# Experts with narrow placement and four row buffers, a three-threshold search, and the final norm inside the last expert

**Profile.** One profiled execution on the slowest core, in us unless ns is written; L12 is line 12 of the kernel. 1 busy time (PEld: TensorE's weight loads), 2 busy tenths in 40 slices (PEclk: granted clock), 3 DMA queues, 4 the chain that ended last, 5 costly groups with the idle time before them and its releaser, 6 DMA issues.

```text
span 4827.1 us, 58389 instructions; the slowest of 8 cores (4794.5 to 4827.1 us)
## 1 busy us (share of the span) xinstructions
PE 3537.1 (73%) x18652; PEld 1626.2 (34%) x18652; DVE 1889.3 (39%) x3295; ACT 1674.8 (35%) x2527; POOL 802.1 (17%) x673
## 2 busy tenths in 40 slices
PE   4555445339887787597778755999998999999980
PEld 2212111114444444243434332333333333333440
DVE  4356566624777676001333334222222222222213
ACT  5476767711677678232121210111111111111103
POOL 0011111011223221001232320111111111111111
PEclk8767666669899898798888866999999999999995
DMA  9300001042322222655242334788788888888858
GB/s 212 71 15 15 15 15 29 9 107 94 75 71 66 66 73 61 123 95 178 90 157 80 122 79 88 133 150 145 135 149 149 137 141 150 148 146 151 145 89 291
DMA packets 338352, 513.95 MB, mean 106 GB/s; under 512 B 142222, under 2 KB 189968, under 8 KB 333456
## 3 DMA queue, kind: packets, MB, share of 16 engines
q0 software_dynamic: 198160, 328.23, 38.5%
q1 hardware_dynamic: 139906, 181.99, 12.1%
HBM read 621.59 MB, written 124.52 MB: 155 GB/s over the span
## 4 chain that ended last, share of the span: by engine, by line
PE 53%; DMA 12%; DVE 11%; ACT 11%; issue 7%; POOL 3%; DVEq 0%; POOLq 0%; ACTq 0%; SPq 0%
PE psum L1603 10%; PE psum L1609 9%; DMA out<-YE,idxi 6%; PE psum L1624 5%; PE psum L1115 5%; PE psum L1240 4%; PE psum L829 3%; PE psum L1405 3%; PE psum L846 2%; DVE EB L1045 2%; PE psum L475 2%; PE psum L467 2%; PE psum L1228 2%; DVE I L610 1%; ACT I L523 1%
## 5 line engine op out<-in xcount | busy, mean ns | idle before, releaser
L1624 PE MATMUL psum<-WD,HT 128*128 128x512 bf16 x2048 | 480.9, 399 | 92.3 <-DVE YE L1677 89.7
L1603 PE MATMUL psum<-XT,WG 128*128 128x512 bf16 x2048 | 501.6, 389 | 14.9 <-DVE XT L1658 14.9
L1609 PE MATMUL psum<-XT,WU 128*128 128x512 bf16 x2048 | 485.0, 380 | 0.0
L1668 DVE TENSOR_TENSOR HT<-psum,SGx 128x512 bf16<-128x512 f32 x256 | 177.1, 692 | 754.9 <-PE psum L1609 749.3
L1645 ACT ACTIVATE SGx<-psum 128x512 f32<-128x512 f32 x256 | 152.9, 597 | 875.0 <-PE psum L1603 857.6
L829 PE MATMUL psum<-xnT,wq 128*128 128x512 bf16 (+1 forms) x1088 | 298.8, 403 | 103.6 <-DMA wq<-w_in 103.6
L484 PE MATMUL psum<-XCB,wg 128*128 128x512 bf16 (+1 forms) x288 | 142.2, 537 | 308.7 <-ACT XCB L542 147.6
L961 ACT ACTIVATE EB<-psum 128x1024 bf16<-128x1024 f32 (+4 forms) x384 | 309.7, 826 | 93.4 <-PE psum L869 52.9
L1624 PEld LDWEIGHTS psum<-WD,HT 128*128 128x128 bf16 x2048 | 206.1, 102 | 360.5 <-issue 145.5
L1603 PEld LDWEIGHTS psum<-XT,WG 128*128 128x128 bf16 x2048 | 185.2, 99 | 306.6 <-issue 125.1
L1609 PEld LDWEIGHTS psum<-XT,WU 128*128 128x128 bf16 x2048 | 201.3, 98 | 244.9 <-issue 5.9
(11 more groups left out here) (183 smaller groups left out, 5438.1 us busy)
## 6 DMA issues: line engine op xcount, KB each, us to landing
WG<-w_exp_gate POOLq DMA_DIRECT2D x32, 2048.0 KB, 14.7
WU<-w_exp_up POOLq DMA_DIRECT2D x32, 2048.0 KB, 24.5
WD<-w_exp_down POOLq DMA_DIRECT2D x32, 2048.0 KB, 28.3
VK<-V_s SPq DMA_DIRECT2D x64, 432.0 KB, 4.4
xin<-x SPq DMA_DIRECT2D x32, 512.0 KB, 8.1
sg_s<-SGB SPq DMA_DIRECT2D x16, 1024.0 KB, 6.1
xt<-x SPq DMA_DIRECT2D x32, 512.0 KB, 4.9
out<-x POOLq DMA_DIRECT2D x32, 512.0 KB, 6.1
```

The source lines that it names most:

```text
L1603: m = e.matmul(banks[2 + u % 2], lhsT=WG[n % 2][:, k, f % 8 * 128:(f % 8 + 1) * 128], rhs=XT[ex % 2][:, k, :], start=(k == 0), stop=(k == 7))
L1609: m = e.matmul(banks[4 + u % 2], lhsT=WU[n % 2][:, k, f % 8 * 128:(f % 8 + 1) * 128], rhs=XT[ex % 2][:, k, :], start=(k == 0), stop=(k == 7))
L1624: m = e.matmul(banks[6 + hf], lhsT=HTv[:, f, s_ * 128:(s_ + 1) * 128], rhs=WD[(ex * 2 + f // 8) % 3][:, f % 8, hf * 512:(hf + 1) * 512], s ...
L1668: e.tensor_tensor(out=HTv[:, f, :], in0=banks[4 + u % 2], in1=SGx[u % 2], op=ALU.mult).then_inc(*up("HT", "HT", u))
```

**Timings so far.**

| what | value |
|---|---|
| median time of 3 runs | 4831.31 us |
| profiled execution, span of its slowest core | 4827.1 us |
| spans of the 8 cores | 4794.5 to 4827.1 us |
| PE busy, share of span | 3537.1 us, 73% |
| DVE busy | 1889.3 us, 39% |
| ACT busy | 1674.8 us, 35% |
| routing stage, about | 2865 to 2976 us of the span |
| expert stage, about | 2976 to 4718 us |
| final norm, about | 4722 to 4827 us |

**Computes.**

```python
D_MODEL, BATCH, SEQ, N_EXPERTS, D_EXPERT, EC_CAPACITY = 1024, 8, 4096, 16, 2048, 2

def rms_norm(x):
    return x * lax.rsqrt(jnp.mean(x * x, axis=-1, keepdims=True) + EPS)

def expert_choice_moe(xn, w_router, w_gate, w_up, w_down):
    B, N, _ = xn.shape
    cap = EC_CAPACITY * N // N_EXPERTS                  # 512 tokens per expert
    aff = jax.nn.softmax(jnp.einsum('bnd,de->bne', xn, w_router), axis=-1)
    g, idx = lax.top_k(aff.transpose(0, 2, 1), cap)     # each expert picks its tokens
    xe = xn[bidx, idx]
    hid = jax.nn.silu(jnp.einsum('becd,edf->becf', xe, w_gate)) * jnp.einsum('becd,edf->becf', xe, w_up)
    ye = jnp.einsum('becf,efd->becd', hid, w_down) * g[..., None]
    return jnp.zeros_like(xn).at[bidx, idx].add(ye)

xn2 = modulate(rms_norm(x), sh2, sc2)
x = x + g2 * expert_choice_moe(xn2, w_router[0], w_exp_gate[0], w_exp_up[0], w_exp_down[0])
return rms_norm(x) * final_norm
```

**Modification.**

- Placement: the slot number of a token is split in a part below 128 (LO) and a quarter (HI, one of four). The one-hot matrix PM has 128 columns and is now the stationary operand; the moving one has 4 x 5 columns, index and affinity times the quarter's mark. The second, combining product is gone. Only expert 0 is placed in the routing stage; expert ex + 1 is placed during expert ex, three tiles per block.
- Experts: four YE buffers, four halves of WD, one XE and one XT; the transposes for the next expert stand between the down products; scatters of one expert no longer wait for each other; the order of weight loads and gather on the queue is changed. Rows accumulate in an internal tensor acc.
- Search: 13 rounds with three thresholds each, two counted on DVE and one by a sum of signs on ACT. Building the columns moves to GpSimd.
- Final norm: during expert 15 all 32 tiles, as they are after expert 14, are loaded into freed weight space, normed and stored to out. The 512 rows of expert 15 are gathered, added to its result, normed apart, and written over their rows of out at the end. The reciprocal root is computed on DVE by three Newton steps.
- Many semaphores take shared names, which changes no wait.

```diff
-        idxf = mem.low("idxf", 64)
+        WD = [mem.top("WD%d" % i, 8 * 1024, BF16).rearrange("p (f n) -> p f n", f=8) for i in range(4)]
+        wd_slot1, wd_slot0 = mem.hi + 2 * 16384, mem.hi + 3 * 16384
+        wg_slot0, wu_slot0 = SB1 - 16384, SB1 - 3 * 16384
...
-            if n >= 3:
-                e.wait_ge(*at("d_mm", (n - 3) // 2, 3, 1))
-            e.dma_start(out=WD[n % 3], in_=wd_d[ex].rearrange("(f p) n -> p f n", p=128)[:, half * 8:(half + 1) * 8, :]).then_inc(*dma("WD%d" % (n % 3), "WD", n))
+            if n >= 4:
+                e.wait_ge(*at("d_mm", (n - 4) // 2, 3, 1))
+            e.dma_start(out=WD[n % 4], in_=wd_d[ex].rearrange("(f p) n -> p f n", p=128)[:, half * 8:(half + 1) * 8, :]).then_inc(*dma("WD%d" % (n % 4), "WD", n))
+
+        def dve_columns(e, ex):
+            if ex >= 2:
+                e.wait_ge(*at("place", (ex - 1) * 32 - 1))
+            e.tensor_tensor(out=RC[ex % 2].rearrange("p (t h c) -> p t h c", t=32, h=4),
+                            in0=HIv[:, :, ex, :].unsqueeze(3).to_broadcast([128, 32, 4, 5]),
+                            in1=colsv[:, :, ex, :].unsqueeze(2).to_broadcast([128, 32, 4, 5]),
+                            op=ALU.mult).then_inc(*up("RC", "RC", ex))
 
         def dve_place(e, ex, ti):
             n = ex * 32 + ti
             if n >= 6:
                 e.wait_ge(*at("place", n - 6))
-            e.tensor_scalar(out=PM[n % 6], in0=iot, scalar1=codeTv[:, ti, ex:ex + 1], scalar2=None,
+            e.tensor_scalar(out=PM[n % 6], in0=iot, scalar1=LOv[:, ti, ex:ex + 1], scalar2=None,
                             op0=ALU.is_equal).then_inc(*up("PM", "PM", n))
 
         def pe_place(e, ex, ti):
             n = ex * 32 + ti
             e.wait_ge(*at("PM", n))
             if ti == 0:
-                pe_take(e, 0, ("RS", ex))
-            e.matmul(banks[0][0:5, :], lhsT=colsv[:, ti, ex, :], rhs=PM[n % 6], start=(ti == 0),
+                e.wait_ge(*at("RC", ex))
+                pe_take(e, 1, ("PL", ex))
+            e.matmul(banks[1][:, 0:20], lhsT=PM[n % 6], rhs=RC[ex % 2][:, ti * 20:(ti + 1) * 20], start=(ti == 0),
                      stop=(ti == 31)).then_inc(*up("place", "place", n))
...
+            e.wait_ge(*at("A8"))
+            for it in range(ROUNDS):
+                e.wait_ge(*at("mid", it))
+                e.activation(out=JS, in_=A8, func=AF.Sign, bias=mid8[:, 2:3], scale=-1.0,
+                             accum_out=cnt8[:, 2:3]).then_inc(*up("signs", "signs", it))
...
-            for it in range(25):
-                wk = 2.0 ** (-(it + 1))
+            for it in range(ROUNDS):
+                wk = 4.0 ** (-(it + 1))
                 if it >= 1:
                     e.wait_ge(*at("lo", it - 1))
-                e.tensor_scalar(out=mid8, in0=lo8, scalar1=wk, scalar2=None, op0=ALU.add).then_inc(*up("dve_search", "mid", it))
+                e.tensor_scalar(out=mid8, in0=k3[:, 0:3], scalar1=wk, scalar2=lo8, op0=ALU.mult,
+                                op1=ALU.add).then_inc(*up("dve_search", "mid", it))
                 e.wait_ge(*at("mid", it))
-                e.tensor_scalar(out=CM8, in0=A8, scalar1=mid8, scalar2=0.0, op0=ALU.is_ge, op1=ALU.add,
-                                accum_out=cnt8[:, 0:1]).then_inc(*up("dve_search", "count", it))
+                for k in range(2):
+                    e.tensor_scalar(out=CN8 if k else CM8, in0=A8, scalar1=mid8[:, k:k + 1], scalar2=0.0, op0=ALU.is_ge, op1=ALU.add,
+                                    accum_out=cnt8[:, k:k + 1]).then_inc(*up("dve_search", "count", it, k))
                 e.wait_ge(*at("total", it))
-                e.tensor_scalar(out=tmp8, in0=banks[1][:, 0:1], scalar1=float(CAP) - 0.5, scalar2=wk, op0=ALU.is_ge,
-                                op1=ALU.mult).then_inc(*up("dve_search", "above", it))
+                e.tensor_scalar(out=tmp8, in0=banks[1][:, 0:1], scalar1=float(CAP) - 0.5, scalar2=None,
+                                op0=ALU.is_ge).then_inc(*up("dve_search", "above0", it))
+                e.wait_ge(*at("above0", it))
+                e.scalar_tensor_tensor(out=tmp8, in0=banks[1][:, 1:2], scalar=float(CAP) - 0.5, in1=tmp8, op0=ALU.is_ge,
+                                       op1=ALU.add).then_inc(*up("dve_search", "above1", it))
+                e.wait_ge(*at("above1", it))
+                e.scalar_tensor_tensor(out=n8, in0=banks[1][:, 2:3], scalar=4096.0 - (2.0 * CAP - 1.0), in1=tmp8, op0=ALU.is_le,
+                                       op1=ALU.add).then_inc(*up("dve_search", "above", it))
                 e.wait_ge(*at("above", it))
-                e.tensor_tensor(out=lo8, in0=lo8, in1=tmp8, op=ALU.add).then_inc(*up("dve_search", "lo", it))
-            e.wait_ge(*at("lo", 24))
+                e.scalar_tensor_tensor(out=lo8, in0=n8, scalar=wk, in1=lo8, op0=ALU.mult,
+                                       op1=ALU.add).then_inc(*up("dve_search", "lo", it))
...
+            for ti in range(6):
+                dve_place(e, 0, ti)
+            e.wait_ge(*at("cols"))
+            e.wait_ge(*at("HI", 3))
+            dve_columns(e, 0)
+            for ti in range(6, 32):
+                dve_place(e, 0, ti)
+            dve_columns(e, 1)
+            dve_places(e, 0)
...
+        XE = mem.low("XE", 4 * D, BF16).rearrange("p (s d) -> p s d", s=4)
+        XT = mem.low("XT", 8 * CAP, BF16).rearrange("p (k t) -> p k t", k=8)
         HTv = mem.low("HT", 16 * CAP, BF16).rearrange("p (f t) -> p f t", f=16)
         SGx = [mem.low("SGx%d" % i, CAP) for i in range(2)]
-        YE = [mem.low("YE%d" % i, D) for i in range(2)]
+        YE = [mem.low("YE%d" % i, D) for i in range(4)]
+        sf = mem.low("sf", 160)
+        homes = [wd_slot0 + i * 4096 for i in range(4)] + [wd_slot1 + i * 4096 for i in range(4)] + [wu_slot0 + i * 4096 for i in range(4)]
+        xo = [mem.at(off, "xo%d" % i, D, F32) for i, off in enumerate(homes)]
+        XO = mem.at(wg_slot0, "XO", 4 * D, F32).rearrange("p (s d) -> p s d", s=4)
+        junkf = psum[:, 0:1024]
...
+        def place_of(ex, f):
+            return [(ex + 1, ti) for ti in range(3 * f, min(3 * f + 3, 32))] if ex + 1 < NE else []
+
+
+        def final_slot(g):
+            return 6 + 3 * g if g < 6 else 18 + g
+
...
+            def load(ti):
+                if ti == 8:
+                    e.wait_ge(*at("u_mm", LAST * 16 + 7))
+                if ti >= 12:
+                    e.wait_ge(*at("outf", ti - 12))
+                e.dma_start(out=xo[ti % 12], in_=acc_d[ti * 128:(ti + 1) * 128, :]).then_inc(*dma("load%d" % (ti % 12), "xo", ti))
+
+            for s_ in range(4):
+                e.wait_ge(*at("added", LAST - 1, s_))
+            e.wait_ge(*at("d_mm", LAST - 1, 3, 1))
+            for ti in range(12):
+                load(ti)
+            for g in range(8):
+                for ti in range(4 * g, 4 * g + 4):
+                    e.wait_ge(*at("yo", ti))
+                    e.dma_start(out=out_d[ti * 128:(ti + 1) * 128, :], in_=xo[ti % 12]).then_inc(*dma("store%d" % (ti % 12), "outf", ti))
+                for ti in range(4 * g, 4 * g + 4):
+                    if ti + 12 < 32:
+                        load(ti + 12)
+            for ti in range(20, 32):
+                e.wait_ge(*at("outf", ti))
 
         def pool_moe(e):
             meet(e, "pool", 6)
 
             def gather(ex):
                 e.wait_ge(*at("idx", ex))
-                if ex >= 2:
-                    e.wait_ge(*at("x_tr", ex - 2, 7))
+                if ex >= 1:
+                    e.wait_ge(*at("x_tr", ex - 1, 7))
                 for s_ in range(4):
-                    e.indirect_dma_start(out=XE[ex % 2][:, s_, :], out_offset=None, in_=xn2_d[:, :],
-                                         in_offset=bass.IndirectOffsetOnAxis(ap=idxiv[:, ex, s_:s_ + 1], axis=0)).then_inc(*dma("XE%d" % (ex % 2), "XE", ex, s_))
+                    e.indirect_dma_start(out=XE[:, s_, :], out_offset=None, in_=xn2_d[:, :],
+                                         in_offset=bass.IndirectOffsetOnAxis(ap=idxiv[:, ex, s_:s_ + 1], axis=0)).then_inc(*dma("XE", "XE", ex, s_))
 
             gather(0)
+            load_d(e, 1, 0)
             for ex in range(NE):
                 if ex + 1 < NE:
+                    if ex >= 1:
+                        load_d(e, ex + 1, 0)
+                    load_d(e, ex + 1, 1)
+                    load_g(e, ex + 1, 0)
                     gather(ex + 1)
-                for half in range(2):
-                    n = ex * 2 + half + 2
-                    if n < 2 * NE:
-                        load_g(e, n // 2, n % 2)
-                for s_ in range(4):
-                    u = ex * 4 + s_
-                    e.wait_ge(*at("YE", u, 1))
-                    if u >= 1:
-                        e.wait_ge(*at("added", u - 1))
-                    e.indirect_dma_start(out=out_d[:, :], out_offset=bass.IndirectOffsetOnAxis(ap=idxiv[:, ex, s_:s_ + 1], axis=0),
```

(182 more changed lines are left out.)

283 lines of the change are left out of this document (122 added, 161 removed).

**Forecast.** PE was taken to bound most of routing, experts and norm, the DMA close behind. 4831 - 224 (experts) - 7 (expert 14) - 26 (routing) - 76 (norm) = 4498 us; predicted 4495 us, range 4440 to 4565.

**Outcome.** The edit saved 6.9% of the run time.

The changed kernel took 4518.34 us (median of 4 runs, 4504.42 to 4745.0) beside 4867.05 us (4830.84 to 5219.5) for the kernel before; the ratio is 0.9313, with a 95% interval of 0.9219 to 0.9408. The profiled execution has a span of 4504.1 us on its slowest core, against 4827.1 us.

A forecast was written before the change was run, and what follows sets the result against it.

The forecast's parts named there:

- PE bounds the experts at 91 to 95 us: Expert stage: with PE as bound, a middle expert falls from 109 us to 91 to 95, say 93, saving 224 us.
- its strongest rival: Experts: DMA is the true bound, experts stay at 109 us, about 4840 us; chances 0.02 within 2%, 0.01 slower.
- A narrow placement costs about 0.1 us, 3 to 4 us for 32: Experts: placement matmuls of 0.384 us, about 10 us per expert, shrink to 0.1 us each, 3 to 4 us for 32.
- The wait for a row buffer, 6 us per expert, goes: Experts: PE's wait for a row buffer, 6 us per expert, goes, as four buffers take all four row groups.
- The 2.4 us per expert that the prediction took off for waits of the transposes: Experts: transposes move between the down products, so their 2.4 us of waiting per expert go.
- Routing saves 26 us: Routing: 13 search rounds take 50 instead of 61 us, narrower placement ahead saves another 15; together 26 us.
- Expert 15 and the norm take 130 us: Last expert and final norm: 206 us falls to 130 with the norm under expert 15, 76 us less.

**Why the prediction was right in its total and off in three of its terms.**

The main cause of the 323 us is the expert stage, 249 of them: experts start 92.1 us apart where they started 108.9 us apart. Two things made room, and each is needed for the whole of it. TensorE's own need fell to 85.7 us per expert, measured by leaving out the reload of the down weights, which took every wait of experts 0 to 14 away; with 12.5 us of wide matmuls added to each expert, experts came 98.3 us apart. And four row buffers let the scatters queue behind the weight loads without holding DVE: with two buffers and serial scatters put back, experts came 101.9 us apart and the kernel took 4648.6 to 4659.7 us. Neither was added alone to the kernel before, so what each gives by itself there is not shown.

**"PE bounds the experts at 91 to 95 us": the number held, the reason did not, and that it held is luck.** The distance is set by the DMA. In the changed kernel TensorE waits 4.9 us per expert for the gathered rows and then restarts slowly: the granted clock was 0.65 and 0.67 in the two stretches of 5 us around such a restart and 1.00 behind them, and 16 down products took 5.3 us right after the wait (median of 14 experts), 3.45 us later. That accounts for the distance: 85.7 + 4.9 + 1.9 = 92.5, beside 92.1 measured. With the gather issued ahead of the gate and up loads, the wait moved to the up weights (63.0 us) and the distance stayed at 92.6 us. In both kernels the DMA share of an expert was 1.06, with no 5 us below 1.01; where TensorE was made the slower one (98.3 us) the share fell to 0.94. The gather is also issued late, after a wait of 13.4 us for the placement of the next expert; that an earlier issue would not shorten the distance follows from a DMA without a free stretch, and no run shows it. With a third of the weight bytes left out the distance fell to 85.7 us and the share to 0.76. So 6.4 x 15 = 96 us of what TensorE would have given are not there. The prediction named the DMA as its strongest rival and gave it 109 us per expert; it is real, but its floor is 92 us. The step that failed put the limit at TensorE: it took 93 us for TensorE's need, which was 85.7, and took the DMA's 92 us, read from the kernel before, for something that fits under it, while the DMA needed all of its 92.1 us. (That 0.84 x 109 us of packet time and the floor are nearly the same number is not explained by any run: in the changed kernel the packet time is 1.06 x 92.1 = 98 us.) By the Trainium skill (DMA: Bandwidth & Descriptors, "Two DMAs through the same engine are not ordered"), descriptors within one queue of one DMA engine start in order. This case's traces agree in kind, as the gather, issued behind weight loads, landed in 20.3 us with the down weights in the queue and in 11.2 us without.

**"A narrow placement costs about 0.1 us, 3 to 4 us for 32": mis-sized.** The block grows from 3.45 to 3.51 us with two of them, 0.03 us each and 1 us for 32, against 10 us for the wide ones. Two terms that the prediction left without a price add to it. The combining product and the wait ahead of it took 2.0 us per expert. And the restart after the wait for a row buffer cost 3 us: in the kernel before, 32 down products took 9.9 us right behind it, at a granted clock of 0.50 for the first 5 us, and 6.9 us at 1.00.

```profile
3304.57 10.02 PE L1624 MATMUL psum<-WD,HT 128*128 128x512 bf16 x32 [6.44 <-DVE YE L1677]
```

So TensorE needs 85.7 us and not 93. Putting 12.5 us of wide matmuls back gave 98.3 us, which is 85.7 + 12.6: where TensorE's need is over the DMA's, it counts in full.

**"The wait for a row buffer, 6 us per expert, goes": right, and too small.** It is gone. But in the new order, with the transposes between the down products, two buffers would cost 9.8 us, as DVE's copies for the transposes stand behind the blocked row group. The 2.4 us per expert that the prediction took off for waits of the transposes hold one wait of 9.3 us for the first gather, which is still there with 11.3 us; without it they are 1.8 us.

**"Routing saves 26 us": right within 2 us.** It saved 24.6 us. Placing one expert narrow in place of two wide saved about 16 (24 us before, 8 us now). The 25 rounds took 2.48 us each, 62 us, and the 13 take 6.0 + 6.4 + 11 x 3.85 = 55 us, 7 less and not 11, since DVE was held up in the first two (the last section shows by what). The rest are smaller differences, such as a shorter wait for the first constants.

**"Expert 15 and the norm take 130 us": off by 18.** They take 148.3 us and save 58 us, not 76. With the norm as a stage of its own again the kernel took 4552.2 us. The term left out that DVE serves both: it was busy 37.5 of 45 us from the start of the last down products, with six of the twelve roots, of twelve small instructions each, starting there, and the down products took 37.9 us instead of 27.8. After them 55 us remained, where 130 us would have left 37. Shorter roots (one Newton step for three) gave back only 4.2 us, as the stores and loads of the twelve row tiles in place then stood in the chain that ends last (61.5% of it in stores, 4.2% before); DVE's work and this round of transfers are thus about equally long.

**The sum.** Experts gave 249 us where 231 were forecast, the norm 58 for 76, routing 25 for 26, and the stages ahead took 9 us in this profile: 323 for 333. Two errors of 18 us with opposite signs met, which is luck. The range, 4440 to 4565 us, was wide enough for either of them alone.

**What to carry to other kernels.**

When two engines are busy for most of a stage (here TensorE 92% and the DMA 84%), work out the floor of each before adding up what is saved on one: take load off the second in one run, and put load on the first in another. When a wait moves to another tensor as the order in the queue changes, and the total stays, as here, look for a lack of transfer time and not for a better order. Ahead of moving work behind a blocked instruction of an in-order engine (here DVE's copies behind a row group), look at how long that instruction can stand. Norm work folded under matmuls competes for the engine that empties PSUM; count its small instructions (here 0.27 us from one to the next) like the large ones.

**What the runs showed of the hardware that had not been expected.**

Small DVE instructions that read only SBUF were held up while GpSimd copied; those that read PSUM were not. In the search of the changed kernel GpSimd builds the columns meanwhile. The timeline of DVE in the second round, beside GpSimd, and in a later one, when GpSimd was done:

```profile
2887.39 1.60 POOL L1458 CAST cols<-R 128x512 bf16<-128x512 f32 x1
2888.63 0.16 DVE L1534 SCALAR_TENSOR_TENSOR b<-psum,b 128x1 f32<-128x1 f32 x1
2888.89 0.16 DVE L1537 SCALAR_TENSOR_TENSOR b<-psum,b 128x1 f32<-128x1 f32 x1
2889.13 1.33 POOL L1460 TENSOR_TENSOR R<-R,cols 128x512 f32<-128x512 f32 x1
2889.15 1.33 DVE L1540 SCALAR_TENSOR_TENSOR b<-b 128x1 f32<-128x1 f32 x1
2890.59 1.63 DVE L1524 TENSOR_SCALAR b<-k,b 128x3 f32<-128x3 f32 x1
2890.59 1.60 POOL L1462 CAST cols<-R 128x512 bf16<-128x512 f32 x1
...
2895.58 0.16 DVE L1540 SCALAR_TENSOR_TENSOR b<-b 128x1 f32<-128x1 f32 x1
2895.84 0.23 DVE L1524 TENSOR_SCALAR b<-k,b 128x3 f32<-128x3 f32 x1
```

The instructions on 1 and 3 columns take 1.33 and 1.63 us, the length of the GpSimd instruction beside them, and 0.16 and 0.23 us alone. The one that reads PSUM (L1534) takes 0.16 us though a cast of GpSimd runs beside it. By the Trainium skill (SBUF — State Buffer, "Who interferes with whom") a DVE instruction with two SBUF inputs contends with a GpSimd one that reads SBUF; L1540 agrees with its 1.33 us.

A 512-column matmul with 5 stationary columns cost 0.31 us in pairs and 0.39 us singly between narrow ones, both more than the 0.216 us of a gate product with 128 stationary columns (3.45 us for 16); a 20-column matmul between products of full size added 0.03 us.
